# High weights against the high and low input side by side in the up-projections

## What was changed

The high and the low input become two halves of one tile `hh`, 256 columns each, for every chunk. In flow "w" one matmul of 512 columns sends the high weights over both halves into a whole bank: high by high lands in the lower 256 columns, high weights by low input in the upper ones. The matmul of the low weights over the high input (256 columns) is added into the upper half. The number of columns that are multiplied stays the same. When a tile leaves PSUM, ScalarE copies the upper half to SBUF, VectorE adds the lower half to it (this frees the bank), and the scaling by `rb`, which was part of the eviction, is an operation of its own on SBUF. In the last up-projection ScalarE's Relu becomes the copy, and VectorE does the add and then max and square in one operation. Flow "h" and the down-projections are unchanged.

```diff
-        hhi = sb("hhi", [P, KD, T], R)
-        hlo = sb("hlo", [P, KD, T], R)
+        hh = sb("hh", [P, KD, 2 * T], R)
+        hhi, hlo = hh[:, :, 0:T], hh[:, :, T:2 * T]
...
# ScalarE
+            def small_terms(b, dst):
+                return e.activation(dst, bank[b][:, T:2 * T], ACT.Copy)
+
-            def middle_tap(kind, j):
+            def middle_tap(kind, j, pair, i):
                 cg = CONV[kind, j]
+                e.wait_ge(s_unit, i + 2)
+                if cg >= 2:
+                    e.wait_ge(s_cv2, 4 * cg - 4)
+                for n in range(2):
+                    small_terms(pair + n, conv_tiles(kind, j, n)[3]).then_inc(s_cvs, 1)
                 for n in range(2):
                     ws, bias, dst, src = conv_tiles(kind, j, n)
-                    e.wait_ge(s_cv0, 2 * cg + n + 1)
+                    e.wait_ge(s_cvr, 2 * cg + n + 1)
...
# ScalarE, last up-projection
                 for n in range(2):
-                    e.activation(mact[:, 2 * g + n, :], bank[b + n][:, 0:T], ACT.Relu).then_inc(s_relu, 1)
+                    small_terms(b + n, mact[:, 2 * g + n, :]).then_inc(s_ms, 1)
...
# VectorE, conv
                 for n in range(2):
-                    e.tensor_tensor(tiles[n][3], bank[pair + n][:, 0:T], rb[:, :], ALU.mult).then_inc(s_cv0, 1)
+                    e.wait_ge(s_cvs, 2 * cg + n + 1)
+                    e.tensor_tensor(tiles[n][3], bank[pair + n][:, 0:T], tiles[n][3], ALU.add).then_inc(s_cv0, 1)
+                for n in range(2):
+                    e.wait_ge(s_cv0, 2 * cg + n + 1)
+                    e.tensor_tensor(tiles[n][3], tiles[n][3], rb[:, :], ALU.mult).then_inc(s_cvr, 1)
...
# VectorE, q and k of the attention (out_of_psum)
                 for n, b in enumerate(FOX_PAIR[kind, j]):
-                    h = 2 * j + n
-                    if h >= 4:
-                        e.wait_ge(s_sc, h - 3)
-                    sl = 4 * (j % 2) + n + (2 if kind == "k" else 0)
-                    e.scalar_tensor_tensor(qk[:, sl, :], bank[b][:, 0:T], P ** -0.5 if kind == "q" else 1.0, rb[:, :], ALU.mult, ALU.mult).then_inc(s_qk, 1)
+                    e.wait_ge(s_qks, at + n + 1)
+                    e.tensor_tensor(tiles[n], bank[b][:, 0:T], tiles[n], ALU.add).then_inc(s_qk0, 1)
+                for n in range(2):
+                    e.wait_ge(s_qk0, at + n + 1)
+                    e.scalar_tensor_tensor(tiles[n], tiles[n], P ** -0.5 if kind == "q" else 1.0, rb[:, :], ALU.mult, ALU.mult).then_inc(s_qk, 1)
...
# VectorE, last up-projection
+                for k in (2 * g, 2 * g + 1):
+                    e.wait_ge(s_ms, k + 1)
+                    e.tensor_tensor(mact[:, k, :], bank[2 * (g % 2) + k % 2][:, 0:T], mact[:, k, :], ALU.add).then_inc(s_relu, 1)
+                for k in (2 * g, 2 * g + 1):
                     e.wait_ge(s_relu, k + 1)
-                    e.tensor_tensor(mact[:, k, :], mact[:, k, :], mact[:, k, :], ALU.mult).then_inc(s_m2, 1)
+                    e.scalar_tensor_tensor(mact[:, k, :], mact[:, k, :], 0.0, mact[:, k, :], ALU.max, ALU.mult).then_inc(s_m2, 1)
...
# TensorE, group
                             if flow == "w":
-                                o = bank[b][:, 0:T]
-                                e.matmul(o, wh[:, k, s], hhi[:, kk, :], start=kk == 0, stop=False)
-                                e.matmul(o, wh[:, k, s], hlo[:, kk, :], start=False, stop=False)
-                                t = e.matmul(o, wl[:, k, s], hhi[:, kk, :], start=False, stop=kk == KD - 1)
+                                e.matmul(bank[b][:, :], wh[:, k, s], hh[:, kk, :], start=kk == 0, stop=False)
+                                t = e.matmul(bank[b][:, T:2 * T], wl[:, k, s], hhi[:, kk, :], start=False, stop=kk == KD - 1)
```

More of the change, by code:

```diff
@@ L228, in two_block_program @@
             sem(n) for n in ("s_fmm", "s_sine", "s_fa", "s_sin", "s_f3", "s_f3d", "s_f4", "s_f4e", "s_zt", "s_zte", "s_dft", "s_dftd", "s_pq", "s_idft", "s_idftd"))
-        s_cv0, s_cv1, s_cv2, s_z, s_silu, s_fact = (sem(n) for n in ("s_cv0", "s_cv1", "s_cv2", "s_z", "s_silu", "s_fact"))
+        s_cvs, s_gus, s_pgs, s_qks, s_ms, s_ginr, s_relu = (sem(n) for n in ("s_cvs", "s_gus", "s_pgs", "s_qks", "s_ms", "s_ginr", "s_relu"))
+        s_cv0, s_cvr, s_cv1, s_cv2, s_z, s_silu, s_fact = (sem(n) for n in ("s_cv0", "s_cvr", "s_cv1", "s_cv2", "s_z", "s_silu", "s_fact"))
         s_gv, s_mean, s_nsq, s_napp, s_mix, s_mixd, s_gu, s_gelu, s_pg, s_pm, s_pd = (
@@ L235, in two_block_program @@
         s_ahi, s_alo, s_row, s_xsum = (sem(n) for n in ("s_ahi", "s_alo", "s_row", "s_xsum"))
-        s_gf, s_sq2, s_both, s_xout, s_v, s_gt, s_ga, s_cum, s_cumd, s_qk, s_nck, s_sc, s_scd, s_ex, s_dv, s_tp, s_pt, s_pv, s_pvt = (
-            sem(n) for n in ("s_gf", "s_sq2", "s_both", "s_xout", "s_v", "s_gt", "s_ga", "s_cum", "s_cumd", "s_qk", "s_nck", "s_sc",
+        s_gf, s_sq2, s_both, s_xout, s_v, s_gt, s_ga, s_cum, s_cumd, s_qk0, s_qk, s_nck, s_sc, s_scd, s_ex, s_dv, s_tp, s_pt, s_pv, s_pvt = (
+            sem(n) for n in ("s_gf", "s_sq2", "s_both", "s_xout", "s_v", "s_gt", "s_ga", "s_cum", "s_cumd", "s_qk0", "s_qk", "s_nck", "s_sc",
                              "s_scd", "s_ex", "s_dv", "s_tp", "s_pt", "s_pv", "s_pvt"))
-        s_sc1, s_hbr, s_x2d, s_x2p, s_pow, s_relu, s_m2, s_sc3, s_rl0, s_rl, s_fd, s_fp = (
-            sem(n) for n in ("s_sc1", "s_hbr", "s_x2d", "s_x2p", "s_pow", "s_relu", "s_m2", "s_sc3", "s_rl0", "s_rl", "s_fd", "s_fp"))
+        s_sc1, s_hbr, s_x2d, s_x2p, s_pow, s_m2, s_sc3, s_rl0, s_rl, s_fd, s_fp = (
+            sem(n) for n in ("s_sc1", "s_hbr", "s_x2d", "s_x2p", "s_pow", "s_m2", "s_sc3", "s_rl0", "s_rl", "s_fd", "s_fp"))
         units = []
@@ L465, in side @@
                         root(2, rln)
+                    elif what == "pool":
+                        e.wait_ge(s_unit, U_IN + 2 * (12 + n // 2) + 2)
+                        e.wait_ge(s_pad, 4)
+                        if n:
+                            e.wait_ge(s_pg, (0, 6, 13, 21)[n])
+                        small_terms(n, pp[:, 0, 16:16 + T]).then_inc(s_pgs, 1)
                     elif what == "early":
@@ L540, in scalar @@
                 if kind in ("x1", "v", "x0"):
-                    middle_tap(kind, j)
+                    middle_tap(kind, j, b, i)
                 elif kind == "gv":
@@ L549, in scalar @@
                 elif kind == "gu":
+                    e.wait_ge(s_unit, i + 2)
+                    for n in range(2):
+                        small_terms(b + n, actT[:, 10 + 2 * j + n, :]).then_inc(s_gus, 1)
                     for n in range(2):
                         u = actT[:, 10 + 2 * j + n, :]
-                        e.wait_ge(s_gu, 2 * j + n + 1)
+                        e.wait_ge(s_ginr, 2 * j + n + 1)
                         e.activation(u, u, ACT.Gelu_apprx_tanh).then_inc(s_gelu, 1)
@@ L560, in scalar @@
                     e.wait_ge(s_rcp, 3)
-                middle_tap(kind, j)
+                middle_tap(kind, j, 2 * (g % 2), U_UP + 2 * g)
                 if kind == "gate":
@@ L579, in scalar @@
                         e.activation(vt[:, n, VW * j:VW * j + w], bank[b][:, 0:w], ACT.Copy, scale=rtot[:, n:n + 1]).then_inc(s_v, 1)
+                if kind != "v" and (kind, j) != ("q", 0):
+                    for kd in ("q", "k") if (kind, j) == ("k", 0) else (kind,):
+                        e.wait_ge(s_unit, U_FOX + 2 if kd != kind else i + 2)
+                        for n, b in enumerate(FOX_PAIR[kd, j]):
+                            if j >= 2:
+                                e.wait_ge(s_sc, 2 * j + n - 3)
+                            small_terms(b, qk[:, 4 * (j % 2) + n + (2 if kd == "k" else 0), :]).then_inc(s_qks, 1)
+                if kind == "v":
                     if j == 7:
@@ L764, in pool_group @@
                     e.wait_ge(s_pg, at)
-                e.tensor_tensor(a0[:, c:c + T], bank[g][:, 0:T], rb[:, :], ALU.mult).then_inc(s_pg, 1)
-                at += 1
+                e.wait_ge(s_pgs, g + 1)
+                e.tensor_tensor(a0[:, c:c + T], bank[g][:, 0:T], a0[:, c:c + T], ALU.add).then_inc(s_pg, 1)
+                e.wait_ge(s_pg, at + 1)
+                e.tensor_tensor(a0[:, c:c + T], a0[:, c:c + T], rb[:, :], ALU.mult).then_inc(s_pg, 1)
+                at += 2
                 for n in range(g + 1):
@@ L989, in vector @@
                     e.wait_ge(s_unit, i + 2)
+                    us = [actT[:, 10 + 2 * j + n, :] for n in range(2)]
                     for n in range(2):
-                        e.tensor_tensor(actT[:, 10 + 2 * j + n, :], bank[b + n][:, 0:T], rb[:, :], ALU.mult).then_inc(s_gu, 1)
+                        e.wait_ge(s_gus, 2 * j + n + 1)
+                        e.tensor_tensor(us[n], bank[b + n][:, 0:T], us[n], ALU.add).then_inc(s_gu, 1)
+                    for n in range(2):
+                        e.wait_ge(s_gu, 2 * j + n + 1)
+                        e.tensor_tensor(us[n], us[n], rb[:, :], ALU.mult).then_inc(s_ginr, 1)
```

(26 more changed lines are left out.)

## The computation

```python
# first block
p = rmsnorm(x, norm_mix) @ w_in                        # 2048 -> 4352: pooling, long convolution, gated mixing
x = x + mixed(p) @ w_out
up = dwconv3(rmsnorm(x, norm_ffn) @ ffn_w_up, ffn_conv_w, ffn_conv_b)   # 2048 -> 2 * 5632
x = x + (silu(gate) * val) @ ffn_w_down                # gate, val = the halves of up
# second block
proj = rmsnorm_2(x, g0) @ fox_w_in                     # 2048 -> 3 * 2048 + 16: q, k, v, forget gates
x = x + rmsnorm_2(attention(q, k, v, f) @ fox_w_out, g1)
h = square(relu(rmsnorm_2(x, g2) @ mlp_w1)) @ mlp_w2   # 2048 -> 8192 -> 2048
x = x + rmsnorm_2(h, g3)
```

## The kernel as it stood

| | before |
|---|---|
| median of 3 runs | 2291.02 us (2288.86 to 2291.63) |
| the profiled execution | 2289.1 us, span 2287.3 us |
| mean granted TensorE clock | 0.991 |
| TensorE matmuls busy | 2228.7 us, 97% |
| VectorE busy | 1281.6 us, 56% |
| ScalarE busy | 971.4 us, 42% |
| GpSimd busy | 100.9 us, 4% |
| DMA | 405.25 MB, mean 177 GB/s |

### Its profile

One profiled execution on the slowest core, in us unless ns is written; L12 is line 12 of the kernel. 1 busy time (PEld: TensorE's weight loads), 2 busy tenths in 40 slices (PEclk: granted clock), 3 DMA queues, 4 the chain that ended last, 5 costly groups with the idle time before them and its releaser, 6 DMA issues.

```text
span 2287.3 us, 40997 instructions
## 1 busy us (share of the span) xinstructions
PE 2228.7 (97%) x18436; PEld 2193.3 (96%) x18436; DVE 1281.6 (56%) x1403; ACT 971.4 (42%) x1031; POOL 100.9 (4%) x86
## 2 busy tenths in 40 slices
PE   7999999999999999999999999979999999999996
PEld 7899999999999999999999999979999999999996
DVE  7656447666666665444865554466544444444445
ACT  5443335444444444443543344445333334443333
POOL 1030001000000000000200000012000000000001
PEclk9999999999999999999999999989999999999998
DMA  9444555555555555555554555445666665555551
GB/s 306 144 148 148 184 185 166 185 188 189 190 190 185 184 185 187 189 191 188 175 169 150 158 154 167 166 129 179 183 190 185 185 186 186 191 191 187 185 185 56
DMA packets 266831, 405.25 MB, mean 177 GB/s; under 512 B 6517, under 2 KB 246181, under 8 KB 248608
## 3 DMA queue, kind: packets, MB, share of 16 engines
q1 hardware_dynamic: 264816, 395.73, 52.7%
q0 software_dynamic: 1264, 5.82, 0.7%
q10 hardware_dynamic: 576, 1.08, 0.1%
HBM read 400.51 MB, written 2.10 MB: 176 GB/s over the span
## 4 chain that ended last, share of the span: by engine, by line
PE 94%; DVE 4%; ACT 1%; DMA 1%; issue 0%; SPq 0%; POOL 0%; DVEq 0%; ACTq 0%
PE bank L1262 17%; PE bank L1263 17%; PE bank L1264 17%; PE bank L1288 11%; PE bank L1287 11%; PE bank L1289 11%; PE bank L1267 2%; PE bank L1268 2%; PE bank L1269 2%; DVE hlo L652 1%; DVE wlo L643 1%; PE bank L1140 1%; DVE M L659 1%; DMA X<-in_x 1%; ACT whi L392 0%; PE bank L1141 0%
## 5 line engine op out<-in xcount | busy, mean ns | idle before, releaser
L643 DVE TENSOR_TENSOR wlo<-raw,whi 128x2048 fp32r<-128x2048 f32 (+1 forms) x374 | 858.1, 2296 | 877.4 <-ACT whi L392 877.2
L392 ACT ACTIVATE whi<-raw 128x2048 fp32r<-128x2048 f32 (+1 forms) x374 | 715.7, 1915 | 911.0 <-PE bank L1289 456.0
L1262 PE MATMUL bank<-hhi,whi 128*128 128x256 f32 x3392 | 960.3, 283 | 32.3 <-DVE wlo L643 17.8
L1263 PE MATMUL bank<-hlo,whi 128*128 128x256 f32 x3392 | 950.6, 280 | 0.0
L1264 PE MATMUL bank<-hhi,wlo 128*128 128x256 f32 x3392 | 949.5, 280 | 0.0
L1262 PEld LDWEIGHTS bank<-hhi,whi 128*128 128x128 f32 x3392 | 639.6, 189 | 41.0 <-DVE wlo L643 19.4
L1263 PEld LDWEIGHTS bank<-hlo,whi 128*128 128x128 f32 x3392 | 642.2, 189 | 0.6
L1264 PEld LDWEIGHTS bank<-hhi,wlo 128*128 128x128 f32 x3392 | 639.7, 189 | 0.0
L1287 PE MATMUL bank<-hhi,whi 128*128 128x256 f32 x2240 | 629.4, 281 | 0.0
L1288 PE MATMUL bank<-hlo,whi 128*128 128x256 f32 x2240 | 627.2, 280 | 0.0
L1289 PE MATMUL bank<-hhi,wlo 128*128 128x256 f32 x2240 | 626.2, 280 | 0.0
(11 more groups left out here) (211 smaller groups left out, 971.2 us busy)
## 6 DMA issues: line engine op xcount, KB each, us to landing
raw<-in_mlp_w SPq DMA_DIRECT2D x128, 1024.0 KB, 5.5
raw<-in_ffn_w_up SPq DMA_DIRECT2D x88, 1024.0 KB, 5.0
raw<-in_ffn_w_down SPq DMA_DIRECT2D x44, 1024.0 KB, 4.8
raw<-in_w_in SPq DMA_DIRECT2D x34, 1024.0 KB, 5.3
raw<-in_fox_w_in SPq DMA_DIRECT2D x32, 1024.0 KB, 5.3
raw<-in_fox_w_in SPq DMA_DIRECT2D x16, 1032.0 KB, 5.4
raw<-in_w_out SPq DMA_DIRECT2D x16, 1024.0 KB, 4.9
raw<-in_fox_w_out SPq DMA_DIRECT2D x16, 1024.0 KB, 4.9
```

Of the source, the lines that this page charges most:

```text
L392: e.activation(whi[i % RING][:, 0:n], raw[i % RAW][:, 0:n], ACT.Copy).then_inc(s_hi, 1)
L643: e.tensor_tensor(wlo[i % RING][:, 0:n], raw[i % RAW][:, 0:n], whi[i % RING][:, 0:n].bitcast(F), ALU.subtract).then_inc(s_lo, 1)
L1262: e.matmul(o, wh[:, k, s], hhi[:, kk, :], start=kk == 0, stop=False)
L1263: e.matmul(o, wh[:, k, s], hlo[:, kk, :], start=False, stop=False)
```

## Forecast, written ahead of the run

TensorE was taken to bound the kernel through how fast matmuls follow one another: 2291 us less 63 for the wide matmul plus 7 for longer evictions gave 2235 us, range 2221 to 2264.

## Timing with the edit

The kernel needs nearly the same time, 0.43% less.

The changed kernel takes 2280.62 us (median of 5 runs, 2279.78 to 2282.39) against 2291.02 us: a ratio of 0.9957, with a 95% interval of 0.9943 to 0.9972. It is faster by 0.4%, 10 us, and not by the 56 us of the prediction.

What follows compares the result with a forecast made beforehand.

Steps and rivals of the forecast that it cites:

- 18.6 ns: High-by-high matmuls of the up-projections: saving forecast each time three matmuls (350.4 ns) become two (331.8 ns), 63 us over 3392.
- TensorE sets the time: Up-projections: TensorE is 94% of the chain of waits, idle only 32.3 us ahead of 3392 high-by-high matmuls.
- Three matmuls take 350 ns: Second up-projection: evictions one group apart give 11.21 us for 96 matmuls, 116.8 ns each, 350.4 ns for three.
- Each matmul of 256 columns takes 10 ns more: Up-projections: 116.8 ns against 106.7 for the columns, read as a weight load not quite fitting behind 256 columns.
- 512 columns take 215 ns: Wide up-projection matmul: 215 ns with its weight load hidden, taken from plain f32 instructions of 512 column-steps.
- the 10 ns is a fixed price of any matmul: Up-projections, rival: only 10 ns x 3392 = 34 us saved, time 2264 us; no separate chance given.
- The evictions cost 7 us: First output projection, pooling and seven later key groups: 2 to 3 longer evictions of 0.37 us each time, 7 us together.
- The steady groups: Up-projections: about 1 us more eviction frees banks well before their rewrite after 10.6 us, so these groups do not wait.

## Review

### Why the prediction was wrong

The direction was right and the size was not: forecast 2235 us with a range of 2221 to 2264, measured 2280.62. The main cause: a fp32r matmul of 512 columns takes 231 ns and not 215. At the places at which the weights lie in this kernel, columns cost 0.45 to 0.46 ns each at the three widths measured from 256 up: 117.5 ns for 256, 176.5 for 384, 231 for 512. Joining two matmuls of 256 saves 2 x 117.5 - 231 = 4 ns and not 18.6. The kernel does this 3392 times, once for each product (one chunk of the input by one tile of output channels): 4.1 ns x 3392 = 14 us, of which the longer evictions take about 3: 2291 - 14 + 3 = 2280. The 16 ns by which the wide matmul was taken too cheap are 54 us, more than the whole miss of 46; that three matmuls take 352.5 ns where 350.4 were read (7 us) and that the evictions cost 4 us less than was put down gave some of it back, by luck and not by the reasoning.

- *TensorE sets the time.* Right: it was 94% of the chain of waits before and after, and its idle time ahead of the high-by-high matmuls of the up-projections was 32.3 us before and 33.8 after.
- *Three matmuls take 350 ns.* Right within 1%: 352.5 ns on average. The two evictions from which it was read span one group, which uses two of the three ring slots of the weights, and the pace differs by slot (356, 348, 353 ns).
- *Each matmul of 256 columns takes 10 ns more than the 106.7 of its columns, as its weight load does not fit behind them.* Half right at most. In matmuls cut to 128 and to 192 columns each instruction took 111.7 ns, whatever its columns, so a floor stands 5 ns above 256 columns' time. That the floor is the weight load was not shown. The other 5.8 ns are no floor: they fell to 1.6 when the weights lay elsewhere in SBUF.
- *512 columns take 215 ns.* Here the prediction failed. It took the price from plain f32 matmuls of 256 columns, which the trace shows as two instructions that take 0.431 us together, and counted each of the two as 512 columns. That did not carry over to a fp32r matmul that reads 512 different columns: 231 ns next to a matmul of 128, of 384 or of 512 columns, so it does not hang on the neighbour; and 228 to 233 ns by slot in the changed kernel as well as with the two halves of the input 16 KB apart, so not on the layout.
- *If the 10 ns is a fixed price of any matmul, 34 us are saved, and with the evictions the time is 2264 us.* This rival was wrong too: with the 768 columns of a product cut into two matmuls of 384 it took 353 ns, no less than in three of 256.
- *The evictions cost 7 us.* Right in kind, too high in size. With three matmuls and the new evictions the kernel took 2293.02 us against 2290.36, 2.7 us more, and its trace shows them in the first up-projection (1.9 us) and in the attention stage (1.1 us). That stage took 324.80 us before and 324.83 after. Its products gained only 2.7 ns each there (351.5 to 348.8 on average), 1.4 us for 512 of them; the evictions took 1.1 us of that, and 0.3 us were not traced to a cause. The steady groups of the second and the last up-projection took the same with the new evictions as before (501.90 and 373.29 us against 501.90 and 373.26), as was said.

The Trainium skill, page "TensorE: Matmul & The Clock Gate", section "LDWEIGHTS (loading the stationary operand)", puts a load at its columns / 1.2, so an estimate of 128 / 1.2 = 107 ns here. The measured floor of 111.7 ns is near it. The Trainium skill, page "TensorE: Matmul & The Clock Gate", section "Back-to-back issue gap", has N / 2.4 + 2.5 ns for a single gap, which gives estimates of 109 and 216 ns for 256 and 512 columns; here 117.5 and 231 ns were measured for fp32r, and the measurement decides.

What makes the columns dear was settled in part. The place of the weights is one cause, shown: moving only the high weights by 64 bytes took the three matmuls from 356 to 340 ns in one ring slot. That reads of weights and of the moving operand meet in SBUF would explain it, but was only argued. The Trainium skill, page "TensorE: Matmul & The Clock Gate", says under "Step-by-step: what each phase is for" that "Loading the next tile's weights doesn't steal SBUF read bandwidth from the running matmul"; the runs show that the place of the weights does change the pace, whatever the path. Why the wide matmul profits so little, with 228 to 237 ns in the second and the last up-projection at every place tried, is open.

### What to carry to other kernels

Take the price of a matmul from rows of the same type and width, or measure it: the 215 ns of a plain f32 instruction with 256 columns said nothing of the 231 ns of a fp32r matmul with 512. Fewer and wider matmuls pay where they get off the floor of one instruction with its weight load (an estimate: below about 240 columns here, 111.7 / 0.46), and hardly above it. If the pace of equal matmuls changes with the buffer that holds their weights, the places in SBUF are worth a try before the instruction stream is: the kernel before with its ring slots laid anew took 2238 and 2240 us in two executions and 2273 and 2276 us in two others, in each of them less than the changed kernel's 2281.

### What the runs showed of the hardware

- A fp32r matmul with its own weight load took 111.7 ns at 128 and at 192 columns alike, with a granted clock of 1.00 in both stretches.
- The pace of the same three 256-column matmuls was 340 to 360 ns by the base addresses of the weights modulo 256 bytes, constant inside a unit, and repeated in the traces of several kernels. It does not need other engines at work: between 2255 and 2260 us of the kernel before VectorE, ScalarE and DMA are at rest, and its matmuls still start 118.8 ns apart, the pace of slot 0 (356 ns for three). The windows of that stretch (busy time and count of each engine, granted clock, DMA share, GB/s):

```profile
2255.00:2260.00 5.00, 5.00 (x45) 5.00 (x44) 0.00 (x0) 0.00 (x0) 0.00 (x0) 1.00 0.00 0
```

- With the high weights at 192 and the low ones at 64 (bytes modulo 256, the input at 0) there are two paces, 340 and 357 ns for three matmuls, which change mostly from one stage to the next, and executions of one kernel lie 35 us apart at nearly the same mean granted clock (0.989 to 0.990). What chooses the pace is open.
